# In expert routing, the one-hot rows times the gates: eight ScalarE scalings per group become one GpSimd product

## What was changed

The eight scalings leave ScalarE. GpSimd multiplies the whole `hot_a` tile of eight tokens (128 x 1024, float32) in place with the gates, which are broadcast along the 128 numbers. It waits for the same semaphore (`oa_hot`) and raises the same one (`oa_set`), for the same 64 groups in the same order. In this stretch GpSimd has nothing else to do.

```diff
@@ routing, block.gpsimd
             pool.drain()
             pool.sem_inc(set_up, 1)
 
+            def gate_a(i, d, n):
+                pool.wait_ge(oa_hot, i + 1)
+                pool.tensor_tensor(oa[:, i % NO, :, :], oa[:, i % NO, :, :],
+                                   kT[:, d % 2, 2, n * GT:(n + 1) * GT].unsqueeze(2).broadcast_to([P, GT, NK]), ALU.mult).then_inc(oa_set, 1)
+
+            for i in range(ND * SLOTS):
+                gate_a(i, i // SLOTS, i % SLOTS)
+
@@ routing, block.scalar
-            def gate_a(i, d, n):
-                act.wait_ge(oa_hot, i + 1)
-                for t in range(GT):
-                    m = act.activation(oa[:, i % NO, t, :], oa[:, i % NO, t, :], ACT.Copy, scale=kT[:, d % 2, 2, n * GT + t:n * GT + t + 1])
-                m.then_inc(oa_set, 1)
-
@@ routing, block.scalar, the loop over slots
                     if j >= 1:
-                        gate_a((j - 1) * SLOTS + s, j - 1, s)
                         if s >= 1:
                             keep((j - 1) * SLOTS + s - 1)
```

## The computation

```python
qry = (xf @ w_query).reshape(T, PEER_HEADS, 2, PEER_DKEY // 2)
sa = jnp.einsum('thd,nd->thn', qry[:, :, 0], sub_keys_a)
sb = jnp.einsum('thd,nd->thn', qry[:, :, 1], sub_keys_b)
va, ia = lax.top_k(sa, PEER_TOPK)
vb, ib = lax.top_k(sb, PEER_TOPK)
...
top_s, pos = lax.top_k(cand, PEER_TOPK)
experts = jnp.take_along_axis(cand_idx, pos, axis=-1).reshape(T, PEER_HEADS * PEER_TOPK)
gates = jax.nn.softmax(top_s.astype(jnp.float32), axis=-1).reshape(T, PEER_HEADS * PEER_TOPK)
...
act = jax.nn.gelu(jnp.einsum('tkd,td->tk', expert_u[eb], xb), approximate=False)
return jnp.einsum('tk,tkd->td', gb * act, expert_v[eb])
```

## Baseline

| what | us |
| --- | --- |
| median of 3 runs (lowest, highest) | 3981.66 (3980.75, 3985.29) |
| the profiled execution, its span | 3974.89, 3973.0 |
| the stretch with the 64 slots | about 1560 to 2022 of the span |
| VectorE busy in 1560:1675, 1675:1790, 1790:1905, 1905:2022 | 99.11, 96.84, 97.81, 99.45 |
| ScalarE busy in the same | 57.59, 57.89, 59.97, 64.59 |
| TensorE busy in the same | 99.19, 97.10, 80.31, 61.55 |
| GpSimd busy in the same | 0, 0, 0, 0 |

### Profiler output for the unedited kernel

One profiled execution on the slowest core, in us unless ns is written; L12 is line 12 of the kernel. 1 busy time (PEld: TensorE's weight loads), 2 busy tenths in 40 slices (PEclk: granted clock), 3 DMA queues, 4 the chain that ended last, 5 costly groups with the idle time before them and its releaser, 6 DMA issues. The chain is left out here.

```text
span 3973.0 us, 40019 instructions
## 1 busy us (share of the span) xinstructions
PE 3473.3 (87%) x13263; PEld 1956.6 (49%) x13263; DVE 2781.2 (70%) x5242; ACT 906.2 (23%) x1899; POOL 1573.6 (40%) x1392
## 2 busy tenths in 40 slices
PE   7665899887888868987559999999999999999995
PEld 2442554334455558887434444444444444444442
DVE  1341437774556627888848889789897898877777
ACT  0031211003556502545521111111111111111110
POOL 1464001760000000000016766567765666666664
PEclk8777899995889879999679999999999999999998
DMA  9764443994111045664269999999999999999997
GB/s 319 239 183 117 150 130 121 375 358 146 52 42 40 19 171 197 222 235 185 85 236 349 388 391 367 366 377 385 385 383 356 390 388 382 342 405 386 385 370 259
DMA packets 358910, 1060.51 MB, mean 267 GB/s; under 512 B 33408, under 2 KB 92080, under 8 KB 354864
## 3 DMA queue, kind: packets, MB, share of 16 engines
q0 software_dynamic: 183872, 664.90, 44.7%
q1 hardware_dynamic: 174832, 393.05, 27.4%
HBM read 992.26 MB, written 65.31 MB: 266 GB/s over the span
## 5 line engine op out<-in xcount | busy, mean ns | idle before, releaser
L2766 PE MATMUL psH<-XT,e_uT 128*128 128x512 f32 x2048 | 931.4, 596 | 10.7 <-ACT e_uT L2803 10.7
L2779 PE MATMUL psY<-e_v,e_W 128*128 128x512 f32 x2048 | 881.5, 592 | 0.0
L2714 POOL DMA_INDIRECT pick_u<-in_expert_u,ids x512 | 669.0, 1307 | 387.6 <-DVE pick_dot L2880 282.6
L2896 DVE SCALAR_TENSOR_TENSOR acc<-pick_v,pick_w,acc 128x1024 f32<-128x1024 f32 x508 | 652.5, 1285 | 171.7 <-DMA pick_v<-in_expert_v,ids 132.0
L2722 POOL DMA_INDIRECT pick_v<-in_expert_v,ids x512 | 574.6, 1122 | 240.5 <-issue 142.9
L2880 DVE CUSTOM_DVE_ANT_0 e_junk<-pick_u,x_rows 128x1024 bf16<-128x1024 f32 x512 | 625.0, 1221 | 22.1 <-DMA pick_u<-in_expert_u,ids 10.7
L2779 PEld LDWEIGHTS psY<-e_v,e_W 128*128 128x128 f32 x2048 | 389.1, 190 | 489.8 <-issue 489.3
L2766 PEld LDWEIGHTS psH<-XT,e_uT 128*128 128x128 f32 x2048 | 371.1, 191 | 382.9 <-issue 369.4
L762 PE MATMUL ps_p<-w_in_sb,hT 128*128 128x512 f32 x896 | 394.7, 601 | 10.3 <-ACT stage L877 10.3
L2803 ACT ACTIVATE e_uT<-psU 128x512 f32<-128x512 f32 x256 | 152.3, 596 | 718.2 <-PE psU L2758 718.2
L762 PEld LDWEIGHTS ps_p<-w_in_sb,hT 128*128 128x128 f32 x896 | 171.0, 193 | 220.1 <-issue 208.9
(11 more groups left out here) (569 smaller groups left out, 4251.0 us busy)
## 6 DMA issues: line engine op xcount, KB each, us to landing
w_query_sb<-in_w_query SPq DMA_DIRECT2D x32, 2048.0 KB, 8.4
e_u<-in_expert_u SPq DMA_DIRECT2D x128, 512.0 KB, 7.2
e_v<-in_expert_v SPq DMA_DIRECT2D x128, 512.0 KB, 10.2
G_d<-G_stage SPq DMA_DIRECT2D x16, 2048.0 KB, 11.3
e_g<-G_d SPq DMA_DIRECT2D x16, 2048.0 KB
w_ada<-in_w_ada POOLq DMA_DIRECT2D x16, 1024.0 KB, 15.1
h_w_in<-in_w_in SPq DMA_DIRECT2D x7, 2048.0 KB, 18.3
w_in_sb<-in_w_in SPq DMA_DIRECT2D x7, 2048.0 KB, 15.9
```

Of the source, the lines that this page charges most:

```text
L2714: pool.indirect_dma_start(gu[:, i % NGU, :], None, io["expert_u"][0], bass.IndirectOffsetOnAxis(ids[:, q % 2, j:j + 1], 0)).then_inc(pu_in ...
L2766: m = pe.matmul(psH[a % 2][:, :], uT[:, a % 2, j, :], XT[:, j, :], start=j == 0, stop=j == KD - 1)
L2779: m = pe.matmul(psY[i % NY][:, :], W[:, (b * NBK + t) % NW, k * P:(k + 1) * P], v[:, t, half_cols(half)], start=t == 0, stop=t == NBK - 1)
L2896: dve.scalar_tensor_tensor(out=sums_q, in0=gv[:, i % NGV, :], scalar=wgt[:, m % 2, o:o + 1], in1=sums_q, op0=ALU.mult, op1=ALU.add).then_i ...
```

## Expected

The prediction took VectorE to bound the stretch: 44 us of waiting, less about 10 absorbed at `r_rstd`, less 6 from the removed scalings, made 28 us and 4008 us, slower by 0.7%, range 3973 to 4045 us.

## Timing with the edit

Slower: a run takes 0.6% more time than it did.

The change makes the kernel slower: 4002.73 us median against 3980.18 us, ratio of the times 1.006, 95% interval 1.0048 to 1.0073. That is 19 to 29 us. One of the ten runs after took 15151 us, in a slow state; it is left out of the ratio and the interval.

What follows compares the result with a forecast made beforehand.

Steps and rivals of the forecast that it cites:

- Removing the scalings gives almost nothing: ScalarE: 156.3 us of scalings leave an engine idle 166.8 us for VectorE; gains 3 us at `r_rstd`, 3 in the tail.
- VectorE waits for GpSimd, too: VectorE beside GpSimd's products: assumed to wait where GpSimd came first, though the rows showed only GpSimd waiting.
- The product runs behind `hot_b`, so most slots are free: Routing slots: product released when `hot_b` has just started; in most slots one-input searches follow, at no cost.
- The net of 28 us: Whole change: 44 us of waiting, less about 10 absorbed by waits for `r_rstd`, less 6 from removed scalings.
- The waiting: VectorE behind `hot_b`: held up by GpSimd's products for 11 us in each of 4 passes, 44 us.
- The gains: Waits for `r_rstd` absorb about 10 us; removed scalings give 6 us, at `r_rstd` and in the tail.
- slots 13 to 15: End of each pass: one-hot tiles follow at once and wait about 2 us each, 6 us a pass.
- two or three slots with other two-input operations: Other slots of each pass: two-input VectorE operations wait for the product, adding 5 us a pass.
- The product itself: GpSimd: each of 64 products of 1024 elements with two inputs takes 1.3 to 2.6 us.
- The strongest counter-case: VectorE in the slots: never waits for GpSimd, so only the 6 us are left, time 3975 us; no separate chance given.
- The other one: Every slot: the product gets in ahead of `hot_b`, costing some 130 us; no separate chance given.

## Review

### Why the prediction was right

**The main cause.** The change takes 156 us of work from ScalarE, which was itself waiting for VectorE, and gives GpSimd 64 products that hold up VectorE, which sets the pace of this stretch (busy 97 to 99 us of each 115). With 64 such products run beside the otherwise unchanged kernel, writing to a tile that nobody reads, the program took 4006.6 us where the kernel before took 3978.0: a loss as large as the change's, without its data path. In the changed kernel VectorE's operations are 38.8 us longer, its waits for `r_rstd` (a factor that ScalarE makes at the start of a pass) 9.0 us shorter; the time from the first one-hot tile to the last is 29.9 us longer. The whole program lost 22.5 us by the medians, 19 to 29 by the interval.

**Removing the scalings gives almost nothing.** Right. ScalarE was idle 167 us before its scalings, waiting for VectorE. The prediction allowed 6 us, 3 at `r_rstd` and 3 in the tail, from the last `hot_b` to the last copy of `G_stage`. With the product left out, and the gates with it, the stretch from the first `hot_a` to that copy became 7.4 us shorter, 3.8 at `r_rstd` and 3.6 in the tail, and the program took 3965.9 us instead of 3978.0. In the changed kernel the tail's part is nearly all lost again (6.6 us where it was 7.0): TensorE's last 16 matmuls wait 1.75 us for the last product and then take 3.70 us at a granted clock of 0.56, where they took 2.05 at 1.00. With half-sized products they took 2.05, and the tail was 4.1 us.

**VectorE waits for GpSimd, too.** The trace of before showed only GpSimd waiting. The trace after shows the other side: `hot_a` of 1.22 us takes 2.92 when a product is under way, ending 1.1 us after it, about its own length. The Trainium skill, SBUF — State Buffer, section "Who interferes with whom", has an exclusive hold for the whole instruction, with whoever issues first going first. The trace after agrees: 1.70 us of waiting at each of 20 places in slots 10 to 14 of the four passes, and with products of half the size 0.84.

**The product runs behind `hot_b`, so most slots are free.** Right. All 64 products begin 0.16 us after `hot_b` has begun, `hot_b` keeps its 1.22 us, and the searches that follow in most of slots 0 to 9 keep theirs (0.29 us for a MAX8 over 128 scores). With 40 products in those slots on GpSimd and the rest left with ScalarE the program took the time of before (ratio 1.0000).

**The size.** The net of 28 us came close (29.4 in the stretch, 22.5 in the program), partly by luck, for two errors nearly cancelled. The waiting was put at 44 us and came to 38.8. The gains were put at 16, which is 10 of waiting absorbed at `r_rstd` and the 6 from the removed scalings, and came to 9.5: 9.0 at `r_rstd` and 0.5 in the tail. The two gains at `r_rstd` don't add up: with the products beside the scalings the waits there shrank by 8.6 us, with the scalings gone and no product by 3.8, with both changes by 9.0. That the program lost 7 us less than the stretch stays open; no run shows whether it lies in other stages or between executions.

Within the waiting, slots 13 to 15 were put at 2 us each, 24 in all. Slots 13 and 14 lose 1.7 each in every pass, 13.6 in all, and what follows slot 15 only 1.8: in two passes a copy out of PSUM (0.55 us) comes first and the operation behind it loses 0.9, in the third searches come after that copy, and after the last pass nobody waits. The "two or three slots with other two-input operations" were put at 20 and lose 23.5 (slots 10, 11 and 12 at 1.7 each in every pass, and over all passes 2.9 in slot 7 and 0.2 in slot 6). The kind was wrong: in slots 10 to 12 it is a one-input operation that waits, `r_posf` (0.17 us became 1.87) or the `CAST` of the picks (0.22 became 1.92). The two-input operation behind them found the product done. The product itself was put at 1.3 to 2.6 us and took 2.81, but its first 1.05 us lie beside `hot_b`, so each wait came out shorter than the 2 us forecast.

**The strongest counter-case**, that VectorE never waits for GpSimd and 6 us are gained, fell with those 20 waits of 1.70 us. The other one, that the product gets in ahead of `hot_b` and costs some 130 us, fell too: `hot_b` kept its 1.22 us in all 64 slots.

### What to carry to other kernels



### What was not expected of the hardware

A VectorE operation of 16 elements with a single SBUF input (`r_posf`, uint32 to float32) waited 1.70 us for GpSimd, as did a float32 to int32 `CAST` of 128 elements (1.92 us instead of 0.22), while MAX8, also with a single input, did not wait (0.29 us). The Trainium skill, SBUF — State Buffer, section "Who interferes with whom", states that copies, casts and tensor_scalar can contend, in a mode that takes both ports. That fits the two that waited here; the trace doesn't show the mode. GpSimd's product cost 1.68 ns for each element of a partition (0.86 us for 512), the same within 0.01 us in its record whether in place with the gates (2.81) or from a constant tile into another (2.81).
